# The last down tile, the norm and two input chunks in token halves, ahead of each second-block mixer

## The diff under test

In the first of the two feed-forward parts of each layer, the last down tile is computed in two token halves of 256, each in a bank of its own: chunks 0 to 7 of the left and of the right half, then chunks 8 to 21 of the left, then of the right. The left half's square, sum of squares and root come during the right half's products. The residual and the input chunks 0 and 1 are made in halves, the left ones before the right half is complete, and the mixer's first three tiles take those two chunks as left halves, then right halves. From chunk 2 on everything is whole as before. One of the four weight splits around the end of the tile now stands behind the right half's root on ScalarE, and behind the part of chunk 2 on VectorE. The 14 small matmuls at this place are left out.

```diff
@@ -920,19 +926,97 @@
                 at_ = slice(kc * P, kc * P + P)
                 hi, lo = high_of(u + t)[:, at_], low_of(u + t)[:, at_]
                 dst = bank[c.homes[t][0]][:, :]
-                pe.matmul(dst, hi, x[:, kc, 0, :], start=kc == 0, stop=False)
-                pe.matmul(dst, lo, x[:, kc, 0, :], start=False, stop=False)
+                pe.matmul(dst, hi, x[:, kc, 0, :], start=kc == 0, stop=False, skip_group_check=True)
+                pe.matmul(dst, lo, x[:, kc, 0, :], start=False, stop=False, skip_group_check=True)
                 if t < width - 1:
                     return
                 c.wait(x_ready)
                 for i in range(width):
                     dst, hi = bank[c.homes[i][0]][:, :], high_of(u + i)[:, at_]
-                    mm = pe.matmul(dst, hi, x[:, kc, 1, :], start=False, stop=kc == 7)
+                    mm = pe.matmul(dst, hi, x[:, kc, 1, :], start=False, stop=kc == 7, skip_group_check=True)
                     if kc == 7:
                         mm.then_inc(unit_done, 1)
                         c.tick("unit")
                 if kc == 7 and summed:
                     pre_sum()
+            def half_sum(b, part, src, start, stop):
+                return pe.matmul(bank[b][:, part], ones[:, :], src[:, part], start=start, stop=stop, skip_group_check=True)
+            def half_piece(dst, u, col, src, kc, part, start, stop):
+                hi, lo = high_of(u)[:, col:col + P], low_of(u)[:, col:col + P]
+                pe.matmul(dst, hi, src[:, kc, 0, part], start=start, stop=False, skip_group_check=True)
+                pe.matmul(dst, hi, src[:, kc, 1, part], start=False, stop=False, skip_group_check=True)
+                return pe.matmul(dst, lo, src[:, kc, 0, part], start=False, stop=stop, skip_group_check=True)
+            def last_down_tile():
+                left, right = free_tile()[:, LEFT], free_tile()[:, RIGHT]
+                u = c.n["unit"]
+                pe.wait_ge(split_done, u + 1)
+                for kc in range(8):
+                    half_piece(left, u, kc * P, mid, kc, LEFT, kc == 0, False)
+                for kc in range(8):
+                    mm = half_piece(right, u, kc * P, mid, kc, RIGHT, kc == 0, False)
+                mm.then_inc(unit_done, 1)
+                c.wait(acc_done, DC - 1)
+                half_sum(2, LEFT, acc, True, False)
+                half_sum(3, RIGHT, acc, True, False)
+                pe.wait_ge(split_done, u + 3)
+                for kc in range(8, FF2C):
+                    mm = half_piece(left, u + kc // 8, kc % 8 * P, mid, kc, LEFT, False, kc == FF2C - 1)
+                mm.then_inc(left_done, 1)
+                for kc in range(8, FF2C):
+                    if kc == 10:
+                        c.wait(sq_left)
+                        half_sum(2, LEFT, sq[1], False, True).then_inc(stat_left, 1)
+                    mm = half_piece(right, u + kc // 8, kc % 8 * P, mid, kc, RIGHT, False, kc == FF2C - 1)
+                    if kc in (15, FF2C - 1):
+                        mm.then_inc(unit_done, 1)
+                c.tick("unit", 3)
+            def stat_right():
+                c.tick("sq_done", DC)
+                pe.wait_ge(sq_done, c.at("sq_done"))
+                half_sum(3, RIGHT, sq[1], False, True).then_inc(stat_done, 1)
+            def halved_chunks(u, n):
+                def high(kc, part):
+                    at_ = slice(kc * P, kc * P + P)
+                    for t in range(3):
+                        dst = bank[c.homes[t][0]][:, part]
+                        for i, w in enumerate((high_of(u + t), low_of(u + t))):
+                            pe.matmul(dst, w[:, at_], x[:, kc, 0, part], start=kc == i == 0 and part == LEFT, stop=False,
+                                      skip_group_check=True)
+                def low(kc, part):
+                    for t in range(3):
+                        pe.matmul(bank[c.homes[t][0]][:, part], high_of(u + t)[:, kc * P:kc * P + P], x[:, kc, 1, part],
+                                  start=False, stop=False, skip_group_check=True)
+                for t in range(3):
+                    free_tile()
+                    pe.wait_ge(split_done, u + t + 1)
+                for kc in range(n):
+                    c.wait(x_left)
+                    high(kc, LEFT)
+                    if kc == 0:
+                        stat_right()
+                    c.wait(low_left)
+                    low(kc, LEFT)
+                for kc in range(n):
+                    c.wait(x_hi)
+                    high(kc, RIGHT)
+                    c.wait(x_ready)
+                    low(kc, RIGHT)
             def first_tiles(order, summed=True, before=None):
@@ -1350,10 +1434,20 @@
                 with c.loop(FF2C // 2 - 2, unit=4, **TILES4):
                     for k in range(4):
                         tile(x)
-                tiles_of(8, mid, (range(0, 8), range(8, 16), range(16, FF2C)), ready=mid_ready)
+                down = range(0, 8), range(8, 16), range(16, FF2C)
+                if embed:
+                    tiles_of(8, mid, down, ready=mid_ready)
+                    return
+                tiles_of(4, mid, down, ready=mid_ready)
+                tiles_of(3, mid, down)
+                last_down_tile()
             def dense(n, n_tiles, part, o, outs0):
+                if n < 6:
+                    if n == 0:
+                        halved_chunks(unit0[0], 2)
+                    return
                 m, kc = BY_THREE[n] if n < len(BY_THREE) else divmod(n, 8)
                 last = 7
                 if n >= n_tiles * 8:
@@ -1524,8 +1618,6 @@
             for layer in range(DEPTH):
                 ffn2()
-                stat_sq()
-                stay_awake(14)
                 if layer == 0:
                     mixer_a()
                     stat_few([tmp[0], tmp[1], sq[1]], [])
@@ -1659,6 +1751,50 @@
             def rms_post():
                 c.wait(stat_done)
                 rstd(bank[2][:, :], 1)
+            def half_rstd(b, part, done):
+                link(act.activation(rs[:, part], bank[b][:, part], ACT.Ln, bias=eps[:, 1:2]))
+                act.activation(rs[:, part], rs[:, part], ACT.Exp, scale=-0.5).then_inc(done, 1)
+            def half_chunk(g, k, part, ready, done):
+                c.wait(ready)
+                act.activation(x[:, k, 0, part], h[:, k, part], ACT.Copy, scale=vec[:, g + k:g + k + 1]).then_inc(done, 1)
+            def last_down_tile():
+                c.wait(unit_done)
+                split(2)
+                done, j = divmod(c.n["sqs"], DC)
+                c.tick("sqs")
+                act.wait_ge(acc_done, done * (DC - 1) + j - 1)
+                c.wait(left_done)
+                act.activation(sq[1][:, LEFT], bank[c.next_tile()][:, LEFT], ACT.Square).then_inc(sq_left, 1)
+                split()
+            def halved_norm(g):
+                c.wait(stat_left)
+                half_rstd(2, LEFT, rstd_left)
+                half_chunk(g, 0, LEFT, h_left, x_left)
+                c.wait(unit_done, 2)
+                act.activation(sq[1][:, RIGHT], bank[c.next_tile()][:, RIGHT], ACT.Square).then_inc(sq_done, 1)
+                half_chunk(g, 1, LEFT, h_left, x_left)
+                c.wait(stat_done)
+                half_rstd(3, RIGHT, rstd_ready)
+                split()
+                half_chunk(g, 0, RIGHT, h_ready, x_hi)
+                half_chunk(g, 1, RIGHT, h_ready, x_hi)
+                square(0)
+                square(1)
+                for k in range(2, DC):
+                    pre_chunk(g, k, h_ready)
+                pre_rstd()
             def tile_square(n, last):
@@ -1888,8 +2024,10 @@
                     for k in range(2):
                         act.activation(px[:, k, 0, :], pf[:, k, :], ACT.Copy).then_inc(p_hi, 1)
                     c.wait(p_ready, 2)
-                for k in range(DC):
+                for k in range(DC if embed else DC - 1):
                     tile_square(3, k == DC - 1)
+                if not embed:
+                    last_down_tile()
             def rest(n_units):
@@ -1986,8 +2124,7 @@
                 if layer == 0:
                     pre_rstd()
                 ffn2()
-                rms_post()
-                rms_pre(g + 16)
+                halved_norm(g + 16)
                 if layer == 0:
                     mixer_a()
                 else:
@@ -2157,6 +2294,54 @@
                     add_square(k)
                     if then is not None:
                         then(k)
+                begin()
+            def halved_residual(g, pre):
+                def part(k, half, made):
+                    dve.scalar_tensor_tensor(prod[k % 2][:, half], y[:, k, half], vec[:, g + k:g + k + 1], rs[:, half],
+                                             ALU.mult, ALU.mult).then_inc(made, 1)
+                def add(k, half, made, done):
+                    c.wait(made)
```

(57 more changed lines are left out.)

## What the kernel has to compute

```python
h = x
for i in range(DEPTH):
    g = norm_g[i]
    h = h + 0.5 * rms_norm(swiglu(rms_norm(h, g[0]), ffn_wi[i, 0], ffn_wo[i, 0]), g[1])
    hn = rms_norm(h, g[2])
    ...
        y = dilated_mixer(hn, a_wqkv[j], a_wo[j], cos, sin)
    ...
        y = window_gqa_mixer(hn, b_wqkv[j], b_wo[j], b_sink[j], cos, sin)
    ...
    h = h + rms_norm(y, g[3])
```

## Baseline

| | before |
|---|---|
| median of 3 runs | 3409.62 us |
| profiled execution, its time | 3409.56 us |
| its span | 3407.7 us |
| TensorE busy | 3335.2 us (98%) |
| VectorE busy | 1837.6 us (54%) |
| ScalarE busy | 1241.5 us (36%) |
| chain that ended last, TensorE's share | 88% |
| chain, VectorE's and ScalarE's share | 6% and 3% |

### One profiled run, no edit

One profiled execution on the slowest core, in us unless ns is written; L12 is line 12 of the kernel. 1 busy time (PEld: TensorE's weight loads), 2 busy tenths in 40 slices (PEclk: granted clock), 3 DMA queues, 4 the chain that ended last, 5 costly groups with the idle time before them and its releaser, 6 DMA issues.

```text
span 3407.7 us, 43209 instructions
## 1 busy us (share of the span) xinstructions
PE 3335.2 (98%) x16908; PEld 2657.2 (78%) x16908; DVE 1837.6 (54%) x2936; ACT 1241.5 (36%) x1878; POOL 336.2 (10%) x240
## 2 busy tenths in 40 slices
PE   9999999999999999999999999999999999999998
PEld 6767888776688887888777778888788876788886
DVE  5766334567753436443566664435644367654436
ACT  3354223424442324232333342224523235532324
POOL 0310000213100010000132200000000002100001
PEclk9999999999999999999999999999999999999999
DMA  4102222321122222223322222232222321122232
GB/s 163 63 32 75 93 99 99 123 68 44 57 81 98 94 99 81 98 98 104 114 69 69 69 81 92 99 105 97 85 96 98 105 95 40 61 101 96 99 105 81
DMA packets 81434, 300.40 MB, mean 88 GB/s; under 512 B 9040, under 2 KB 9040, under 8 KB 80640
## 3 DMA queue, kind: packets, MB, share of 16 engines
q1 hardware_dynamic: 78624, 284.20, 24.7%
q0 software_dynamic: 1568, 11.98, 0.9%
q10 hardware_dynamic: 1088, 2.10, 0.2%
HBM read 296.14 MB, written 2.10 MB: 88 GB/s over the span
## 4 chain that ended last, share of the span: by engine, by line
PE 88%; DVE 6%; ACT 3%; issue 1%; POOL 1%; DMA 1%; ACTq 0%; DVEq 0%; POOLq 0%
PE bank L879 25%; PE bank L881 25%; PE bank L880 25%; PE bank L923 2%; PE bank L924 2%; PE bank L930 2%; DVE wl L2054 1%; ACT sc L1738 1%; PE bank L1433 1%; PE bank L1445 1%; PE bank L1193 1%; PE bank L1174 1%; PE bank L1488 1%; PE bank L1132 1%; DVE sc L2345 1%
## 5 line engine op out<-in xcount | busy, mean ns | idle before, releaser
L879 PE MATMUL bank<-x,wh 128*128 128x512 f32 x2632 | 1052.9, 400 | 16.5 <-DVE h L2498 5.7
L881 PE MATMUL bank<-x,wl 128*128 128x512 f32 x2632 | 1026.8, 390 | 0.0
L880 PE MATMUL bank<-x,wh 128*128 128x512 f32 x2632 | 1025.7, 390 | 0.0
L1577 ACT ACTIVATE wh<-raw 128x1024 fp32r<-128x1024 f32 x528 | 558.1, 1058 | 1151.9 <-PE bank L881 1086.6
L2054 DVE TENSOR_TENSOR wl<-raw,wh 128x1024 fp32r<-128x1024 f32 x528 | 675.7, 1281 | 544.2 <-ACT wh L1577 543.0
L879 PEld LDWEIGHTS bank<-x,wh 128*128 128x128 f32 x2632 | 494.6, 188 | 137.5 <-issue 30.6
L881 PEld LDWEIGHTS bank<-x,wl 128*128 128x128 f32 x2632 | 494.4, 188 | 105.2
L880 PEld LDWEIGHTS bank<-x,wh 128*128 128x128 f32 x2632 | 495.3, 188 | 98.0 <-issue 3.4
L879 PE MATMUL bank<-mid,wh 128*128 128x512 f32 x1216 | 474.9, 391 | 0.5 <-DVE wl L2054 0.5
L881 PE MATMUL bank<-mid,wl 128*128 128x512 f32 x1216 | 473.1, 389 | 0.0
L880 PE MATMUL bank<-mid,wh 128*128 128x512 f32 x1216 | 473.1, 389 | 0.0
(11 more groups left out here) (349 smaller groups left out, 3338.8 us busy)
## 6 DMA issues: line engine op xcount, KB each, us to landing
raw<-stream SPq DMA_DIRECT2D x528, 512.0 KB, 3.3
raw_apart<-stream SPq DMA_DIRECT2D x10, 512.0 KB, 3.6
sm<-small POOLq DMA_DIRECT2D x2, 2144.0 KB, 10.6
tb<-tab POOLq DMA_DIRECT2D x2, 1728.0 KB, 14.8
h<-x_t ACTq DMA_DIRECT2D x4, 512.0 KB, 6.8
out_t<-h SPq DMA_DIRECT2D x8, 256.0 KB, 2.1
tba<-tab_a POOLq DMA_DIRECT2D x1, 1152.0 KB, 8.0
pf<-p_t POOLq DMA_DIRECT2D x2, 512.0 KB, 5.2
```

The costliest lines, as they stand in the source:

```text
L879: pe.matmul(dst, hi, src[:, kc, 0, :], start=start, stop=False)
L880: pe.matmul(dst, hi, src[:, kc, 1, :], start=False, stop=False)
L881: return pe.matmul(dst, lo, src[:, kc, 0, :], start=False, stop=stop)
L1577: act.activation(high_of(n)[:, :], raw_of(n)[:, :], ACT.Copy).then_inc(hi_done, 1)
```

## On the chip

The edit hardly moved the run time (+0.13%).

The changed kernel takes 3414.81 us (median of 22 runs, 3411.82 to 3417.0), the kernel before 3410.4 us in the same rounds (22 runs, 3406.78 to 3412.18). The ratio is 1.0013 with a 95% interval of 1.0007 to 1.0019: 4.4 us slower. The profiled execution took 3414.97 us, its span 3412.8 us.

The account below looks back on a forecast made before the run. TensorE was taken to bound the kernel, except for the wait behind the last down tile. Chunk 2 1.5 us sooner less 0.7 us for half products, at two places, gave 1.6 to 1.8 us: 3407.8 us, range 3403.5 to 3410.8.

Parts of the forecast that it names:

- The start of chunk 2 is what counts: Behind the last down tile: TensorE is not waited for from chunk 2 on, so its start must move, twice in the kernel.
- Chunk 2 starts about 8.5 us behind the tile instead of 10.0: From the down tile's end through the right half's root and VectorE to the third input chunk: 1.5 us gained.
- the sum: Path to chunk 2: root 2.4 us, six half operations about 0.4 each, part 0.75, split 1.22, addition 0.69, then 1.0.
- Half products cost 0.7 us a tile: Last down tile: 132 half-width products at 0.118 to 0.120 us replace 66, 15.7 us instead of 15.0.
- Net gain: 1.5 less 0.7, so 0.8 us a boundary: Sooner chunk 2 less the longer tile: 0.8 us for each of two places, 1.6 to 1.8 us in all.
- The clock: TensorE's clock falling without fill matmuls would act like the 3416 us case; slower by over 0.2% got 0.05.
- half products 0.15 us apart: Strongest opposite case: weight loads bound half products, 4 us per tile and more in chunks, about 3416 us; over 0.2% slower 0.05.

## Looking back

### Why the prediction was wrong

The prediction forecast 3407.8 us, a gain of 1.6 to 1.8 us; the kernel got 4.4 us slower (3414.81 against 3410.4 us). The change acts at two places, here called boundaries: each goes from the last down tile over the start of the mixer's first whole input chunk, chunk 2, to the mixer's own statistics. The main cause is the granted clock of TensorE. With the 14 fill matmuls gone and 3.2 us of waiting (1.1 us behind the left and 2.1 us behind the right halves of chunks 0 and 1), it fell to 1.2 GHz for 3.2 us at both boundaries of the profiled execution, which lengthened each by 1.6 us. Putting 12 fill matmuls into the two waits of each boundary kept the clock at 2.4 GHz and brought the stretch behind chunk 2 from 17.6 to 16.0 us, and the kernel, in the same rounds, from 3414.11 to 3411.85 us. Taking the fills out of the old kernel, with nothing in halves, brought the fall there and cost 3.6 us.

Step by step:

- *The start of chunk 2 is what counts, as TensorE has no wait behind it.* This held. Behind chunk 2 TensorE was busy without a wait at both boundaries; the stretch took 15.8 us before, 16.0 us after at the same clock.
- *Chunk 2 starts about 8.5 us behind the tile instead of 10.0.* Right, and a little better: 8.2 us. The steps are those of the sum, their sizes less so, and the errors cancelled in part, which is luck: the root of the right half came after 2.2 us (2.4 in the sum), the six half operations on VectorE took 2.9 us (2.4 in the sum), the part of chunk 2, the weight split of 1.22 us that moved onto the path and the addition 2.4 us together (2.7 in the sum), and chunk 2 started 0.8 us later (1.0 in the sum).
- *Half products cost 0.7 us a tile.* Nearly: at 0.12 us apart they cost 0.9 us. With only the tile in halves the tile took 15.9 us instead of 15.0. The estimate came from the fill matmuls, which have another shape and format, so its closeness is partly luck.
- *Net gain: 1.5 less 0.7, so 0.8 us a boundary.* This step failed even at full clock. It counted the time from the end of the tile, and in the old kernel the sums of squares lie behind that end, inside the 10.0 us. The change put the sums over the earlier tiles and the left half's own, 1.3 to 1.4 us of TensorE, ahead of that end. The prediction booked their absence behind the tile and left out their presence in it. The tile grew by 2.2 us, not 0.7. In the old kernel a good part of this work cost nothing, as it ran while ScalarE squared the last tile. Moving the right half's share, 0.44 us, back to such a place took 0.4 us out of each tile and delayed nothing; with that and 8 fills behind the right halves the kernel took 3410.71 us against 3410.55 before, which can't be told apart.
- *The clock: a fall for want of the fill matmuls was named as a way to a slower kernel, but stands in the sum at nothing.* The mechanism was there, its weight was not: a loss over 0.2% got 5%, and the price beside it, about 4 us a tile, was that of half products 0.15 us apart, which did not come (0.12 us); a fall costs 1.6 us. The row of fills filled 3.29 us of a 5.6 us gap in the old kernel, and the changed kernel has waits of 1.1 and 2.1 us within 8.2 us with nothing in them. That the total idle time of TensorE grows, from 0.7 to 3.2 us, was readable from the prediction's own numbers: 8.5 us up to chunk 2, with only 4.1 us of products of two chunks in them.

The two errors in numbers: per boundary +0.6 us at full clock (15.0 + 10.0 + 15.8 = 40.8 us before, 17.2 + 8.2 + 16.0 = 41.4 us with the fills) in place of -0.8 us, and +1.6 us for a fall. Two boundaries with a fall each give 4.4 us; with a fall at one of them only, as in one of the two executions traced, it is 2.8 us.

The Trainium skill's page "TensorE: Matmul & The Clock Gate" (section "Part 1: The HAM clock gate") says that the slow clock is the default state and that activity releases it. The traces agree: with 12 small matmuls on constants in the waits the clock was 1.00 in all four boundaries of two executions. The same section says of the first rise of the clock in a kernel that its moment isn't tied to the kernel's start and varies from run to run. What varied here is a fall in mid-kernel: with the same instructions the second boundary had 17.6 us behind chunk 2 in one execution and 16.0 us in another.

Three things stay open. How often the clock falls in the changed kernel was seen in two executions only: three of four boundaries. What the fills are worth in time, 2.3 us, is the difference of two medians of 11 runs that overlap (3411.07 to 3415.09 and 3408.81 to 3413.44 us); the traces put it at 1.6 us a fall. And the times alone, without the traces, tell the changed kernel with fills from the kernel before in neither of two comparisons (1.0006, 0.9997 to 1.0016, and 1.0005, 0.9996 to 1.0014).

### What to carry to other kernels

When work is pulled ahead of a point, start the sum before that point, not at it: what vanishes behind it has to be booked in front of it, and work that ran under another engine's wait was free there. When a change removes fill matmuls or opens new waits on TensorE, list the waits that remain and add the price of a slow stretch behind them to the sum, here 1.6 us each time. And making the first steps of a chain in halves helps only the work that needs one half: here the first whole chunk still hung on the right half's root, six half operations and a weight split, and started only 1.8 us sooner behind the tile.

### What was not expected of the hardware

The granted clock of TensorE falls at the same places of one program in some executions and not in others. In the changed kernel the second boundary had a clock of 0.68 from 2780 to 2784 us in one execution and of 1.00 in another. So it was near 2820 us, in the second mixer, where the change does nothing: 0.70 and 1.00. The two executions differed by 3.5 us in span (3412.8 and 3409.3 us). From the end of the boundary's stretch to the end of the kernel one took 615.2 us (2797.58 to 3412.8) and the other 613.7 us (2795.64 to 3409.3), about the price of one more fall.

The place near 2820 us shows it across kernels too. Here are two stretches of the kernel before, and then of the changed kernel with the 12 fills:

```profile
2810.00:2815.00 5.00, 1.94 (x10) 0.88 (x9) 4.89 (x13) 1.25 (x5) 3.44 (x2) 1.00 0.00 0
2815.00:2820.00 5.00, 5.00 (x33) 3.55 (x34) 3.62 (x17) 3.04 (x9) 0.00 (x0) 1.00 0.00 2
...
2810.00:2815.00 5.00, 1.90 (x9) 0.94 (x8) 4.86 (x14) 1.31 (x4) 3.44 (x2) 0.91 0.00 0
2815.00:2820.00 5.00, 5.00 (x27) 3.43 (x25) 2.29 (x11) 2.21 (x6) 0.00 (x0) 0.75 0.01 3
```

TensorE was idle for 3.1 us of the first 5 us in both, and the clock fell in one only. It fell near this place in six of the eight executions traced in this case, and these took 614.7 to 615.7 us from the end of the second boundary to the end of the kernel, the other two 613.7 and 614.1 us. Runs of one kernel here lie up to 5 us apart; single falls that come in some executions only account for at least part of it, and a change of a few us has to be judged by stretches of the trace beside the medians.
